# Eight experts of a two-layer network: 96 slots on four 32-column tiles with unsplit fp32 weights, in place of 128 slots with weights split in two

## The chip, the cores and the metric

One core of a Trainium2 chip runs the whole program. TensorE (PE) multiplies, VectorE (DVE), ScalarE (ACT) and GpSimd (POOL) do the element-wise work, SyncE (SP) issues nearly all loads. PSUM has eight banks, ps[0] to ps[7], each 128 partitions of 512 fp32 numbers. The metric is the device time of one execution in microseconds; less is better. TensorE's clock has two levels, 1.2 and 2.4 GHz, and the profile shows which of them was granted as a share of the higher.

## What is computed

The input is 256 tokens of width 1024 in fp32, the depth is two layers. Layer 0 has a gated MLP mixer and a dense SwiGLU block, layer 1 attention with forget gates and a block of eight experts; each layer has two layer norms and ends with a gated embedding. What matters here is the block of experts:

```python
logits = (x @ w_router).astype(jnp.float32)
top_vals, top_idx = lax.top_k(logits, TOP_K)            # TOP_K = 2 of N_EXPERTS = 8
weights = jax.nn.softmax(top_vals, axis=-1)
combine = jnp.sum(jax.nn.one_hot(top_idx, N_EXPERTS) * weights[..., None], axis=-2)
out = jnp.zeros_like(x)
for e in range(N_EXPERTS):
    out = out + combine[..., e:e + 1] * swiglu(x, w_gate[e], w_up[e], w_down[e])
# swiglu(x, g, u, d) = (silu(x @ g) * (x @ u)) @ d, with g, u of 1024 x 3584 and d of 3584 x 1024
```

One expert's weights are 3 x 1024 x 3584 fp32 numbers, 44.04 MB (42 loads of 1 MiB); the eight have 352.3 MB.

## The kernel before

The weights of every stage come in granules of 1 MiB: 128 partitions of four times 512 numbers. `gate` and `up` have 1024 input rows, so 512 of their output columns are two granules (`half` 0 and 1); of `down` 256 rows are a granule. SP loads granule g into slot g % 6 of `raw` (`load`, `wait_load`), when the granule six before it has been split. ScalarE rounds it to `wh` (line 538 in loops, 532 elsewhere), VectorE writes the rest, `raw - wh`, to `wl` (line 858, 853), each with three slots; at a few places GpSimd does (line 502). The product of two fp32 operands is then three matmuls (`mm3`), rounded by rounded, rounded by rest and rest by rounded, which all stand on one line, `mm`, 1372. The semaphores `hi`, `lo` and `used` of a stream count granules that are rounded, split and read.

The experts take their tokens by slots. After the router, VectorE ranks each expert's tokens, and `sel` marks which token has which of 128 slots. TensorE gathers the expert's tokens with `xh`, `xl` (the two parts of the stream h) against `sel`: 32 matmuls of 128 columns into banks 4 and 5, from which ScalarE and VectorE make `xeh` and `xel`. An expert has seven blocks of 512 hidden columns. For each block TensorE does gate into bank 0 and up into bank 1 (24 matmuls of 512 columns each), ScalarE the silu `sg`, VectorE the product `hb`, TensorE turns it (`hidden_turn`, line 1820, four transposes), ScalarE and VectorE split it to `bth` and `btl`, and `expert_down` adds into banks 2 and 3, always one block late. In the first block stand also the scatter of the expert before (its output scaled by the slots' weights, split to `ysh`, `ysl`, and spread with `sel_t` into banks 4 to 7, which VectorE adds to `acc`) and the transposes of the next selection. Near its end the expert gathers the tokens of the next. The order on each engine is written out in the code; nothing is scheduled by a planner. The seven blocks are a loop on each engine inside the loop over experts. If an expert had more than 128 tokens (`cnt_i`), all eight would be run once more for the tokens beyond.

Behind the loop the last expert is scattered, the layer norm follows (`norm`, with the centring on line 896), and then the embedding's gate (`ple`), whose weights are a second stream of four granules: ScalarE rounds them on line 532, GpSimd subtracts the first two on line 502.

## Time and profile before

| | us |
|---|---|
| median of 3 runs (1660.43 to 1660.86) | 1660.54 |
| the profiled execution | 1658.83 |
| its span, from the first to the last instruction | 1657.0 |
| TensorE busy, of the span | 1598.1 |
| VectorE busy | 1284.6 |
| ScalarE busy | 1027.1 |
| GpSimd busy | 41.3 |

The experts' loop takes up the stretch from about 612 to 1607 us. The page lists busy time by engine, then the span in forty slices of 41.4 us, with TensorE's granted clock and the rate of the loads; then the costliest groups of instructions by line. A matmul's record is longer than the time it holds the engine, since the next one starts while it is still running out: how long one holds the engine is read from start to start. Busy times are joined where records overlap. The DMA share of a stretch is the mean busy share of the core's 16 DMA engines; a little over 1 is possible, as packets overlap.

### The profile page before, as it was taken

How to read it: one execution, taken by the hardware profiler on the slowest of the kernel's cores; microseconds unless marked ns; L12 is line 12 of the kernel's file. 1: busy time of each engine (PE TensorE's matmuls, PEld its weight loads, DVE VectorE, ACT ScalarE, POOL GpSimd, SP SyncE). 2: the span in 40 equal slices, each digit the busy share in tenths (PEclk: the TensorE clock that was granted, in tenths of full speed). 3: DMA queues.
4: the chain of work that ended last, by engine and by line, in shares of the span. 5: the costliest groups of instructions: out<-in, count | busy, mean ns of one | idle time of the engine just before them, and what ended most of it. 6: DMA issues, size and time to landing. Idle time of an engine off the chain costs nothing.

```text
span 1657.0 us, 20954 instructions
## 1 busy us (share of the span) xinstructions
PE 1598.1 (96%) x7543; PEld 1327.3 (80%) x7543; DVE 1284.6 (78%) x1060; ACT 1027.1 (62%) x837; POOL 41.3 (2%) x47
## 2 busy tenths in 40 slices
PE   7999999998999979999999999999999999999986
PEld 6887788887788868888888888888888888888865
DVE  5776555557745579889889889889889889889887
ACT  4433543444445457777777777777777777777762
POOL 3011000001000010000000000000000000000011
PEclk9999999999999979999999999999999999999998
DMA  9864555463453219999999999999999999989970
GB/s 368 294 263 132 183 198 182 166 214 127 161 201 102 77 51 361 368 336 356 371 337 361 376 327 352 381 330 351 379 334 352 379 333 366 379 316 368 365 280 26
DMA packets 194867, 464.09 MB, mean 280 GB/s; under 512 B 7456, under 2 KB 7472, under 8 KB 194320
## 3 DMA queue, kind: packets, MB, share of 16 engines
q1 hardware_dynamic: 192448, 453.01, 75.1%
q0 software_dynamic: 2384, 10.60, 1.6%
q8 instruction: 24, 0.39, 0.1%
q14 instruction: 11, 0.09, 0.0%
HBM read 462.53 MB, written 1.05 MB: 280 GB/s over the span
## 4 chain that ended last, share of the span: by engine, by line
PE 87%; DVE 7%; issue 3%; ACT 2%; DMA 1%; ACTq 0%; DVEq 0%
PE ps L1372 83%; DVE wl L858 2%; PE ps L1820 1%; PE ps L1389 1%; DVE acc L896 1%; DVE acc L1301 1%; ACT wh L538 1%; DVE htl L868 0%; DMA ws_raw<-in_gm_w_s_dram 0%; DVE stats L905 0%; PE ps L1700 0%; DVE ysl L1291 0%; ACT L538 0%; PE ps L1721 0%; PE ps L1592 0%
## 5 line engine op out<-in xcount | busy, mean ns | idle before, releaser
L858 DVE TENSOR_TENSOR wl<-raw,wh 128x2048 fp32r<-128x2048 f32 x372 | 844.8, 2288 | 132.1 <-ACT wh L538 131.7
L538 ACT CAST wh<-raw 128x2048 fp32r<-128x2048 f32 x372 | 712.6, 1917 | 263.2 <-PE ps L1372 263.1
L1372 PE MATMUL ps<-wh,xeh 128*128 128x512 f32 x896 | 355.0, 396 | 1.9 <-DVE wl L858 1.9
L1372 PE MATMUL ps<-wh,xel 128*128 128x512 f32 x896 | 350.0, 391 | 0.0
L1372 PE MATMUL ps<-wl,xeh 128*128 128x512 f32 x896 | 349.5, 390 | 0.0
L1372 PE MATMUL ps<-wh,hth 128*128 128x512 f32 x608 | 243.2, 400 | 8.7 <-DVE htl L868 4.4
L1372 PE MATMUL ps<-wl,hth 128*128 128x512 f32 x608 | 239.9, 395 | 0.0
L1372 PE MATMUL ps<-wh,htl 128*128 128x512 f32 x608 | 239.5, 394 | 0.0
L1372 PE MATMUL ps<-wh,bth 128*128 128x512 f32 x560 | 218.7, 391 | 1.8 <-DVE btl L868 1.6
L1372 PE MATMUL ps<-wh,btl 128*128 128x512 f32 x560 | 218.0, 389 | 0.0
L1372 PE MATMUL ps<-wl,bth 128*128 128x512 f32 x560 | 217.9, 389 | 0.0
L1372 PEld LDWEIGHTS ps<-wh,xeh 128*128 128x128 f32 x896 | 168.7, 188 | 35.9 <-DVE wl L858 2.5
L1372 PEld LDWEIGHTS ps<-wh,xel 128*128 128x128 f32 x896 | 168.5, 188 | 35.9
L1372 PEld LDWEIGHTS ps<-wl,xeh 128*128 128x128 f32 x896 | 168.8, 188 | 33.6
L853 DVE TENSOR_TENSOR wl<-raw,wh 128x2048 fp32r<-128x2048 f32 x52 | 118.7, 2291 | 82.7 <-ACT wh L532 82.6
L1372 PEld LDWEIGHTS ps<-wh,hth 128*128 128x128 f32 x608 | 116.4, 191 | 33.8 <-DVE htl L868 7.8
L532 ACT CAST wh<-raw 128x2048 fp32r<-128x2048 f32 x56 | 106.4, 1908 | 55.0 <-PE ps L1372 54.6
L1372 PEld LDWEIGHTS ps<-wh,htl 128*128 128x128 f32 x608 | 116.2, 191 | 24.9
L1372 PEld LDWEIGHTS ps<-wl,hth 128*128 128x128 f32 x608 | 116.5, 192 | 23.5
L1372 PEld LDWEIGHTS ps<-wh,bth 128*128 128x128 f32 x560 | 105.2, 188 | 24.0 <-DVE btl L868 1.8
L1372 PEld LDWEIGHTS ps<-wh,btl 128*128 128x128 f32 x560 | 105.1, 188 | 22.1
L1372 PEld LDWEIGHTS ps<-wl,bth 128*128 128x128 f32 x560 | 105.2, 188 | 21.6
(233 smaller groups left out, 1100.1 us busy)
## 6 DMA issues: line engine op xcount, KB each, us to landing
raw<-in_moe_w_gate_dram SPq DMA_DIRECT2D x114, 1024.0 KB, 6.9
raw<-in_moe_w_up_dram SPq DMA_DIRECT2D x112, 1024.0 KB, 7.0
raw<-in_moe_w_down_dram SPq DMA_DIRECT2D x112, 1024.0 KB, 6.3
raw<-in_gm_w_in_dram SPq DMA_DIRECT2D x14, 1024.0 KB, 14.6
raw<-in_ffn_w_gate_dram SPq DMA_DIRECT2D x14, 1024.0 KB, 5.0
raw<-in_ffn_w_up_dram SPq DMA_DIRECT2D x14, 1024.0 KB, 5.9
raw<-in_ffn_w_down_dram SPq DMA_DIRECT2D x14, 1024.0 KB, 4.8
raw<-in_fox_w_in_dram SPq DMA_DIRECT2D x12, 1024.0 KB, 5.1
```

The costliest lines, as they stand in the source:

```text
L532: nc.scalar.copy(wh[:, ss], raw[:, slot]).then_inc(st["hi"], 1)
L538: nc.scalar.copy(wh[:, gs % SPL], raw[:, gs % RAW]).then_inc(s0["hi"], 1)
L853: nc.vector.tensor_tensor(wl[:, ss], raw[:, slot], wh[:, ss].bitcast(F32), ALU.subtract)\
L858: nc.vector.tensor_tensor(wl[:, gs % SPL], raw[:, gs % RAW], wh[:, gs % SPL].bitcast(F32), ALU.subtract).then_inc(s0["lo"], 1)
L896: return nc.vector.scalar_tensor_tensor(out=t[:, m, part], in0=t[:, m, part], scalar=mv[:, m, 0:1], in1=gain, op0=ALU.subtract, op1=ALU.mult)
L1301: nc.vector.tensor_tensor(part, part, ps[4 + i][:, :], ALU.add).then_inc(sc_added, 1)
L1372: return nc.tensor.matmul(o, a, b, start=start, stop=stop)
L1389: last = nc.tensor.transpose(ps[6 + n % 2][:, c * P:(c + 1) * P], src, ident[:, :])
L1820: last = nc.tensor.transpose(ps[6][:, c * P:(c + 1) * P], hb[:, 0, c * P:(c + 1) * P], ident[:, :])
```

## The change

Four things change, all for the experts.

Slots: an expert has 96 instead of 128 (`CAP`); if one had more than 96 tokens, all eight would be run in two more rounds (`ROUNDS` is 3).

Matmuls: the weights are used as they land, in plain fp32, as the moving operand. The stationary operand is 32 tokens by 128 rows, so a matmul uses 32 of the array's 128 columns and writes 32 partitions of PSUM: four tiles, told apart by the output's partitions. A chunk of weights is 128 rows of 1024 output columns (512 of gate and the same 512 of up, or 1024 of down), in four quarters q of 256. Tiles 0 to 2 have token groups 0 to 2 for the first three quarters, tile 3 has the fourth quarter for all three groups. `PIECES` lists (tile, quarter, number of quarters): three matmuls of two quarters, 512 columns, and six of one, 256 columns. Gate stands in the first and up in the second half of each quarter, so both come from two neighbouring slots of the ring. Banks 0 and 1 take gate and up, 2 and 3 the output; partitions 96 to 127 hold the fourth quarter folded.

Loads: for the experts `raw`, the slots of `wh` and `wl` (now one tile, `split`) and the place of `hth` and `htl` are one ring of 14 slots. Nothing is split, so a slot is free once TensorE has read it.

Around: all experts' tokens are gathered once ahead of the loop (`every`, 384 columns at a time, copied to `xt`; `expert_x` copies one expert's part to `xe`). The output is no longer weighted by slot before the scatter; `add_weighted` weights by token. `unfold` brings the folded quarter back by way of `y_fold`. The three roundings of the last gate's weights stand ahead of the last `unfold` on ScalarE. The loop over blocks is unrolled inside the loop over experts.

```diff
+RING = 14
+CAP = 96
+G3 = 32
...
-    G_TAIL = G_MOE + NE * G_EXP + 2
-    assert G_EXP % RAW == 0 and G_BLK % SPL == 0 and G_BLK == RAW
+    CYC = G_EXP // RING
+    ROUNDS = -(-S // CAP)
+    NQ = CAP * 4
+    assert G_EXP % RING == 0 and RING == RAW + 2 * SPL + 2 and ROUNDS * CAP >= S and CAP == 3 * G3
+    RING_SLOT = (4, 5, 0, 1, 2, 3, 8, 9, 10, 11, 6, 7, 12, 13)
+    GX_BANK = (0, 1, 4, 5, 6, 7, 0, 1, 4, 5, 6, 7, 4, 5, 6, 7)
 
     LAST_BANKS = (4, 5, 0, 1)
+    SC_BANK = (5, 6, 7, 3)
+    PIECES = ((0, 0, 2), (1, 0, 2), (2, 0, 2), (3, 0, 1), (3, 1, 1), (0, 2, 1), (1, 2, 1), (2, 2, 1), (3, 2, 1))
...
+    h = keep("h", [P, T, D])
+    ring, _ = at("ring", [P, RING, 4, W], F32, cursor[0])
     raw = keep("raw", [P, RAW, 4, W])
-    wh = keep("wh", [P, SPL, 4, W], F32R)
-    wl = keep("wl", [P, SPL, 4, W], F32R)
-    h = keep("h", [P, T, D])
+    split = keep("split", [P, SPL, 2, 4, W], F32R)
...
+        for idx in range(G_EXP):
+            if idx < RAW:
+                sp.wait_ge(streams[0]["lo"], G_MOE - RAW + 1 + idx)
+            elif idx < RING - 2:
+                sp.wait_ge(streams[0]["used"], G_MOE - (1 if idx < RING - 4 else 0))
+            elif idx < RING:
+                sp.wait_ge(gx_full, 2 * KD)
+            else:
+                sp.wait_ge(streams[0]["used"], G_MOE + idx - RING + 1)
+            ring_load(idx, ring_source(idx, 0))
...
+        def unfold(ready, hi, fold, done):
+            act.wait_ge(s0["used"], ready)
+            nc.scalar.copy(ysh[0:CAP, 0:W], ps[2][0:CAP, :]).then_inc(hi, 1)
+            nc.scalar.copy(ysh[0:CAP, W:W + 2 * P], ps[3][0:CAP, 0:2 * P])
+            for q in range(3):
+                nc.scalar.copy(y_fold[q * G3:(q + 1) * G3, :], ps[2 + q // 2][CAP:P, q % 2 * 2 * P:(q % 2 + 1) * 2 * P])\
+                    .then_inc(fold, 1)
+            act.wait_ge(fold, done)
+            nc.scalar.copy(ysh[0:CAP, W + 2 * P:D], y_fold[0:CAP, :]).then_inc(hi, 1)
...
+        for n in range(SPL):
+            round_hi(n, 1)
+        unfold(USED_TAIL + G_EXP, last_hi, last_folded, 3)
...
+                def hidden(j):
+                    n = dve.snap(e * (2 * NJ) + (2 * j + 1))
+                    dve.wait_ge(e_silu, n)
+                    nc.vector.tensor_tensor(m_hb[:, 0:2 * P].rearrange("p (q n) -> p q n", n=P),
+                                            ps[0][:, :].rearrange("p (q x) -> p q x", x=2 * P)[:, :, P:2 * P],
+                                            m_sg[:, 0:2 * P].rearrange("p (q n) -> p q n", n=P), ALU.mult)
+                    dve.wait_ge(e_silu, n + 1)
+                    nc.vector.tensor_tensor(m_hb[:, 2 * P:NQ], ps[1][:, P:2 * P], m_sg[:, 2 * P:NQ], ALU.mult)\
+                        .then_inc(e_hid, 1)
...
+        def gather(done, at_e):
 
             for half in range(2):
-                for c in range(4):
-                    last = mm(ps[2 + half][:, c * P:(c + 1) * P], zeros[:, :], zeros[:, :], c == 0, c == 3)
-            return last
-        def gather(n):
-            pe.wait_ge(sel_ready, n * (T + 1) - 1)
-            for q in range(2):
-                for c in range(4):
-                    k = slice((4 * q + c) * P, (4 * q + c + 1) * P)
-                    o = ps[4 + q][:, c * P:(c + 1) * P]
+                pe.wait_ge(every_ready, at_e + half)
+                for k in range(KD):
+                    n = half * KD + k
+                    before = [b for b in range(n) if GX_BANK[b] == GX_BANK[n]]
+                    if before:
+                        b = before[-1]
+                        pe.wait_ge((gx_act, gx_dve)[b % 2], done * KD + (b // 2 + 1))
+                    o = ps[GX_BANK[n]][:, 0:NQ]
                     for m in range(T):
-                        mm(o, xh[:, m, k], sel[:, m, :], m == 0, False)
-                        last = mm(o, xl[:, m, k], sel[:, m, :], False, m == T - 1)
-                last.then_inc(gx_full, 1)
+                        one = every[:, m, 4 * half:4 * half + 4, :].rearrange("p e s -> p (e s)")
+                        mm(o, xh[:, m, k * P:(k + 1) * P], one, m == 0, False)
+                        last = mm(o, xl[:, m, k * P:(k + 1) * P], one, False, m == T - 1)
+                    last.then_inc(gx_full, 1)
...
+                def gate_up(j):
                     for half in range(2):
-                        if gathered is not None:
-                            pe.wait_ge(gx_lo, gathered - (1 - half))
-                        pe.wait_ge(s0["lo"], gv + (half + 1))
+                        idx = gu_at(j) + 2 * half
+                        slot = landed(idx)
+                        assert landed(idx + 1) == slot + 1
                         for c in range(4):
                             k = 4 * half + c
-                            last = mm3(ps[bank][:, :], xeh[:, k, :], xel[:, k, :], (gs + half) % SPL, c, k == 0,
-                                       k == KD - 1)
-                        last.then_inc(s0["used"], 1)
-                def hidden_turn(n):
-                    pe.wait_ge(e_hid, n)
-                    for c in range(4):
-                        last = nc.tensor.transpose(ps[6][:, c * P:(c + 1) * P], hb[:, 0, c * P:(c + 1) * P],
+                            for t, q, n in PIECES:
+                                grp, n0 = (t, q) if t < 3 else (q, 3)
+                                o = ps[q // 2][t * G3:(t + 1) * G3, q % 2 * 2 * P:(q % 2 + n) * 2 * P]
+                                both = ring[:, slot:slot + 2, c, n0 * P:(n0 + n) * P]
+                                last = mm(o.rearrange("p (q x n) -> p q x n", q=n, x=2),
+                                          xe[:, k, grp * G3:(grp + 1) * G3],
+                                          both.rearrange("p x (q n) -> p q x n", q=n), k == 0 and q != 1,
+                                          k == KD - 1 and (n == 2 or q != 0))
+                        last.then_inc(s0["used"], 2)
...
+                def down(j, k):
+                    if k == 0:
+                        pe.wait_ge(bt_ready, pe.snap(e * NJ + (j + 1)))
+                    slot = landed(down_at(j) + k)
+                    for kk in range(2):
+                        c = 2 * k + kk
+                        for t, q, n in PIECES:
+                            grp, n0 = (t, q) if t < 3 else (q, 3)
+                            tok = (m_bt[:, j % 2, c, grp * G3:(grp + 1) * G3] if c < 3
+                                   else m_bt[:, j % 2, grp, CAP:P])
+                            last = mm(ps[2 + q // 2][t * G3:(t + 1) * G3, q % 2 * 2 * P:(q % 2 + n) * 2 * P], tok,
+                                      ring[:, slot, 2 * kk + n0 // 2, n0 % 2 * 2 * P:(n0 % 2 + n) * 2 * P],
+                                      j == 0 and c == 0 and q != 1, j == NJ - 1 and c == 3 and (n == 2 or q != 0))
+                    last.then_inc(s0["used"], 1)
...
+                pe.wait_ge(xe_ready, xe_before(r, e1))
+                gate_up(0)
+                pe.wait_ge(gx_act, gx_before(r))
+                pe.wait_ge(gx_dve, gx_before(r))
+                pe.wait_ge(st_copied, e1)
+                scatter()
+                hidden_turn(0)
                 for j in range(1, NJ):
-                    gj = pe.snap(g0 + j * G_BLK)
-                    ej = pe.snap(e * NJ + j)
-                    pe.wait_ge(e_silu, ej)
-                    gate_or_up(gj - 2, G_MOE - 2, 0)
-                    hidden_turn(ej)
-                    gate_or_up(gj, G_MOE, 1)
-                    expert_down(ej, gj + 2, G_MOE + 2, j == 1, False)
-                hidden_turn(e1 * NJ)
-                gather(e + (rnd_no + 2))
-                expert_down(e1 * NJ, g0 + (G_EXP - 2), G_MOE - 2, False, True)
+                    gate_up(j)
```

The first place is TensorE's work at the start of an expert: its first matmuls, and where the scatter begins. Before, word for word (`wh`, `wl` the split weights, `xeh`, `xel` the split tokens, bank 0 for gate):

```order
L1810 ISA [waits gx_lo]
L1372 MATMUL ps0<-wh_50,xeh_123 128x512 [waits lo_split0]
L1372 MATMUL ps0<-wl_51,xeh_123 128x512
L1372 MATMUL ps0<-wh_50,xel_124 128x512
...
L1372 MATMUL ps4<-ysh_62,sel_t_126 128x512 [waits ys_lo]
L1372 MATMUL ps4<-ysl_127,sel_t_126 128x512
...
L1372 MATMUL ps1<-wh_50,xeh_123 128x512 [waits lo_split0]
```

and now (`ring` the weights as loaded, `xe` the tokens; banks 0 and 1 each hold quarters of gate and up):

```order
L1822 ISA [waits xe_ready]
L1401 MATMUL ps0<-ring_50,xe_64 32x512 [waits ring_landed1,ring_landed0]
L1401 MATMUL ps0<-ring_50,xe_64 32x512 x2
L1401 MATMUL ps0<-ring_50,xe_64 32x256 x2
L1401 MATMUL ps1<-ring_50,xe_64 32x256 x4
...
L1873 ISA [waits st_copied,gx_dve,gx_act]
L1401 MATMUL ps5<-ysh_68,sel_t_67 128x512 [waits y_lo]
L1401 MATMUL ps5<-ysl_69,sel_t_67 128x512
...
L1845 MATMUL ps4<-ident_71,m_hb_128 128x128 [waits e_hid]
```

The wait for split weights has become one for two landed loads, three matmuls of 128 columns of weights and 512 of stream have become nine smaller ones, each on a quarter of the array, and the scatter now has gate and up ahead of it instead of gate alone.

The second place is ScalarE's work behind the loop over experts. Before (`ysh` is the last expert's output, line 532 rounds the last gate's weights, `std` belongs to the norm):

```order
L757 ACTIVATE ysh<-ps,wslot 128x512 x2
L532 CAST wh<-raw 128x2048 [waits raw_landed2_0,lo_split0]
L555 ACT_TABLE_LOAD
L555 ACTIVATE std<-var 128x1 [waits ln_var1]
L532 CAST wh<-raw 128x2048 [waits raw_landed2_1]
L547 CAST hth<-ps 128x4x128 [waits tp_filled1] x2
L532 CAST wh<-raw 128x2048 [waits raw_landed2_2]
```

and now (`split` takes the rounded weights):

```order
L583 CAST split<-raw 128x2048 [waits used0,raw_landed2_0]
L583 CAST split<-raw 128x2048 [waits used0,raw_landed2_1]
L583 CAST split<-raw 128x2048 [waits used0,raw_landed2_2]
L814 CAST ysh<-ps 96x512 [waits used0]
L815 CAST ysh<-ps 96x256
L817 COPY y_fold<-ps 32x256 x3
L820 CAST ysh<-y_fold 96x256 [waits last_folded]
L606 ACT_TABLE_LOAD
L606 ACTIVATE std<-var 128x1 [waits ln_var1]
```

The three roundings, for whose results GpSimd's two subtractions wait, have moved from between the steps of the norm to the front, and the output is copied in six instructions instead of two.

## Rows read from the trace of the kernel before

**Rows 1.** The page: TensorE's busy time, and GB/s in 40 slices.

```profile
PE 1598.1 (96%) x7543; PEld 1327.3 (80%) x7543; DVE 1284.6 (78%) x1060; ACT 1027.1 (62%) x837; POOL 41.3 (2%) x47
GB/s 368 294 263 132 183 198 182 166 214 127 161 201 102 77 51 361 368 336 356 371 337 361 376 327 352 381 330 351 379 334 352 379 333 366 379 316 368 365 280 26
```

**Rows 2.** Busy times by stretch: length, busy by engine, clock, DMA share, GB/s.

```profile
5.00:60.00 55.00, 50.27 (x221) 40.95 (x221) 35.49 (x36) 26.30 (x25) 9.14 (x15) 1.00 1.04 390
660.00:665.00 5.00, 5.00 (x24) 4.14 (x23) 4.25 (x3) 3.39 (x3) 0.00 (x0) 1.00 1.03 407
875.40:999.60 124.20, 123.92 (x578) 103.12 (x578) 108.68 (x69) 92.40 (x65) 0.00 (x0) 1.00 0.96 355
```

**Rows 3.** The chain of waits: start, us on the chain, what.

```profile
859.62 1.57 issue
...
881.69 16.37 PE ps L1372 x72
...
983.82 1.57 issue
```

**Rows 4.** Timeline of TensorE, a hidden turn and the gather: start, us, instruction.

```profile
852.28 0.60 PE L1820 MATMUL ps<-ident,hb 128*128 128x128 f32 x4
...
852.89 0.28 PE L1372 MATMUL ps<-sel,xh 128*128 128x128 f32 x1
853.00 0.28 PE L1372 MATMUL ps<-sel,xl 128*128 128x128 f32 x1
```

**Rows 5.** Groups by line and form, TensorE: busy us, mean ns.

```profile
L1820 PE MATMUL ps<-ident,hb 128*128 128x128 f32 x224 | 33.5, 271 | 0.0
L1372 PE MATMUL ps<-ysh,sel_t 128*128 128x512 f32 x36 | 14.2, 395 | 2.8 <-DVE ysl L1291 2.8
```

**Rows 6.** Plain fp32 matmuls: min/median/max ns of one; a run on the timeline.

```profile
L1372 PE MATMUL ps<-v,ws_t x32: 377/379/483, 95.9 to 122.4; 128*128 128x256 f32 x32
...
95.93 1.89 PE L1372 MATMUL ps<-v,ws_t 128*128 128x256 f32 x8
```

**Rows 7.** Timeline, the router's matmuls with eight columns of weights.

```profile
591.40 0.22 PE L1372 MATMUL ps<-hth,wrl 128*8 128x128 f32 x1
...
591.46 0.22 PE L1372 MATMUL ps<-htl,wrh 128*8 128x128 f32 x1
```

**Rows 8.** Timeline, a matmul and the weight load for the next.

```profile
845.02 0.39 PE L1372 MATMUL ps<-wl,xeh 128*128 128x512 f32 x1
845.02 0.19 PEld L1372 LDWEIGHTS ps<-wh,xel 128*128 128x128 f32 x1
```

**Rows 9.** Timeline, silu on ScalarE and the product on VectorE.

```profile
620.38 0.60 ACT L783 ACTIVATE sg<-ps 128x512 f32<-128x512 f32 x1
...
848.50 0.68 DVE L1322 TENSOR_TENSOR hb<-ps,sg 128x512 f32<-128x512 f32 x1
```

**Rows 10.** Timeline ahead of the loop: selection, first gather matmul, first gate matmuls.

```profile
603.17 0.48 DVE L1221 TENSOR_SCALAR sel<-iota,slots 128x128 fp32r<-128x128 f32 x2
...
603.80 0.45 PE L1372 MATMUL ps<-sel,xh 128*128 128x128 f32 x1 [1.48 <-DVE sel L1221]
...
612.36 0.73 PE L1372 MATMUL ps<-wh,xeh 128*128 128x512 f32 x1
...
613.32 0.63 PE L1372 MATMUL ps<-wh,xel 128*128 128x512 f32 x1
613.75 0.63 PE L1372 MATMUL ps<-wh,xeh 128*128 128x512 f32 x1
```

**Rows 11.** Timeline behind the loop: output copies, GpSimd's subtractions, centring.

```profile
1608.17 1.26 ACT L757 ACTIVATE ysh<-ps,wslot 128x512 fp32r<-128x512 f32 x2 [2.05 <-issue]
...
1611.31 9.44 POOL L502 TENSOR_TENSOR wl<-raw,wh 128x2048 fp32r<-128x2048 f32 x2 [1011.03 <-ACT wh L532]
...
1613.69 7.60 DVE L896 SCALAR_TENSOR_TENSOR acc<-acc,mv,par_b 128x512 f32<-128x512 f32 x2
...
1628.09 1.53 DVE L896 SCALAR_TENSOR_TENSOR acc<-acc,mv,par_b 128x512 f32<-128x512 f32 x2
```

More of the change, by code:

```diff
@@ new lines, in _ @@
+        gathered(0)
+        experts(None)
+        act.wait_ge(route_ready, 1)
+        with act.If(act.value_load(cnt_i[0:1, 0:1], min_val=0, max_val=S) > CAP):
+            with act.Fori(1, ROUNDS) as r:
+                act.wait_ge(s0["used"], act.snap(G_MOE + r * (NE * G_EXP)))
+                for m in range(T):
+                    nc.scalar.copy(xh[:, m, :], h[:, m, :]).then_inc(xh_ready, 1)
+                gathered(r)
+                experts(r)
+            act.wait_ge(s0["used"], USED_ALL)
@@ new lines, in scatter_part, with experts, landed @@
+            return mm(ps[bank][:, :], sel_t[0:CAP, tok], ysl[0:CAP, part], False, True)
+        def experts(r):
+            with pe.Fori(0, NE) as i:
+                e = i if r is None else pe.snap(r * NE + i)
+                e1 = pe.snap(e + 1)
+                lands = [pe.snap(e * (16 * CYC) + 16 * (c + 1)) for c in range(CYC)]
+                def landed(idx):
+                    pe.wait_ge(ring_landed[idx % RING], lands[idx // RING])
+                    return RING_SLOT[idx % RING]
+                def gate_up(j):
```

449 lines of the change are left out of this document (209 added, 240 removed).

## The prediction

> **What bounds the kernel now.** I read the page first, for the whole: TensorE is busy in 96% of the span, and from the sixteenth to the thirty-eighth of forty slices the loads move 316 to 381 GB/s [rows 1]. So the kernel's last 1000 us, the eight experts, press on two resources, and which of them ends last has to be read from that stage. Next I took the busy times of one whole expert: TensorE 123.92 of 124.20 us at the full clock, VectorE 108.68, ScalarE 92.40, the DMA engines at 0.96 of their time with 355 GB/s [rows 2]. Then the chain of waits: from the start of one expert to that of the next 124.20 us pass (859.62 to 983.82; 124.17 over several), and inside an expert 72 matmuls of 512 columns take 16.37 us, 227.4 ns each [rows 3]. TensorE's own work adds up: an expert has 28 granules of gate and up and 14 of down, 12 matmuls each, so 504 × 227.4 ns = 114.6 us; 28 turns of the hidden tile at 0.11 us ((0.60 − 0.27) / 3) are 3.1 us and 32 gather matmuls, 0.11 us apart, 3.5 us [rows 4, 5]; eight scatter matmuls (the 36 rows of ysh and as many of ysl serve nine scatters [rows 5]) 1.8 us; the transposes and weighting of the selection 0.7 us. That is 123.7 of 124.17: TensorE paces the experts without stalls, and splitting the weights on ScalarE and VectorE is covered work.
>
> **The change, part by part.** Times below are of the profiled execution, whose own time is 1658.83 us with a span of 1657.0; the median of the runs shown, 1660.54, lies 1.7 above it, and I move both by the same difference.
>
> *Rounds.* Slots fall from 128 to 96; an expert with over 96 tokens would cost two more rounds of all weights. The reference's router, worked out on its inputs, gives the experts 81, 56, 68, 64, 60, 56, 69 and 58 tokens: one round, as before.
>
> *The matmuls.* In place of six matmuls of 512 columns per chunk of 1024 output columns (6 × 227.4 = 1364 ns) stand nine unsplit fp32 ones, 3072 columns in all, on four tiles of 32 array columns. The trace has plain fp32 matmuls: v with ws_t, 256 columns. The program has 16 of them, the trace 32 records, so each is issued as two, and eight records one after the other take 1.89 us, of which the last is 0.379 to its end: (1.89 − 0.379) / 7 = 216 ns per record, 432 ns per 256 columns [rows 6]. A chunk is twelve such pieces. Nothing in this trace runs on column tiles, so the price is bounded: all four at once 12 / 4 × 432 = 1296 ns, none 12 × 432 = 5184 ns. I take the lower end, since the pieces are cut so that each tile gets 768 columns, and since what else could pace them is shorter: a matmul with a small weight load follows another after 60 ns [rows 7], so 18 records need 1080 ns, and a weight load runs beside the matmul before it (both start at 845.02) [rows 8]. 84 chunks × 1.296 = 108.9 us.
>
> *The rest of an expert on TensorE.* Scatter stays at 1.8 us; 21 turns instead of 28 are 2.3; two selection transposes 0.2; the gather leaves the loop. Seven times per expert the array changes from four tiles to the whole and back; if each of 14 changes lets the pipeline run empty, it costs the part of a record that isn't streaming, 379 − 216 = 163 ns, 2.3 us in all (least: nothing). The loop's body grows to some 3000 records, and its back branch falls on the engine that bounds; ScalarE shows 1.57 us of issue there, TensorE itself none [rows 3]; I take half, 0.8. Sum: 108.9 + 1.8 + 2.3 + 0.2 + 2.3 + 0.8 = 116.3 us an expert, 7.9 less than now.
>
> *Waits inside.* After gate and up of block 0 the hidden tile needs silu and product; at 512 columns these are 0.60 and 0.68 us [rows 9], here 384, with the hand-overs some 1.5 us. The 1.8 us of scatter hide it; later blocks have a whole down granule, 2.6 us. The unfolding of the fourth quarter (six ScalarE copies, some 2.2 us) lies beside gate and up of block 0, 10.4 us. No engine but TensorE is near its limit once the split is gone.
>
> *The loads.* An expert is 44.04 MB; in 116.3 us that asks for 379 GB/s. The ring holds 14 MB ahead when the loop starts, so over all eight 337.6 MB must arrive in 930 us, 363 GB/s. The queue gave 390 over 55 us at the kernel's start and 407 in one stretch of 5 us [rows 2], so I let TensorE stay the bound. The Trainium skill puts the HBM limit of one core at about 358 GB/s (DMA: Bandwidth & Descriptors, Specifications); by it an expert could not fall below 123 us. The 390 speaks against that; what it would do is rival 2.
>
> *Ahead of the loop.* All gathers now stand here: 64 matmuls of 384 columns where 32 of 128 and eight clearing ones stood. They began at 603.80 [rows 10]; two more small VectorE steps and selections three times as wide (0.24 us each now) make it 604.65. The clock is then at its lower level: a 512-column matmul takes 427 ns (613.32 to 613.75), so 384 columns 320 ns, until about 615.2. 33 fit; the other 31 at 0.75 × 227 = 171 ns end at 620.5, the copies out of PSUM beside them. The first expert starts at 620.7 instead of 612.36, but no longer has six matmuls at the lower clock (1.2 us).
>
> *Behind the loop.* Before: 612.36 + 8 × 124.17 + 1.2 = 1606.9; after: 620.7 + 8 × 116.3 = 1551.1: −55.8 us. Then comes a stall that the change moves by the way. VectorE's first two centring operations took 7.60 us, the next two 1.53; GpSimd's two subtractions ran from 1611.31 for 9.44 us beside the first [rows 11]. Now the three roundings that release them stand ahead of ScalarE's last copies. They can start after the last hidden tile's copy, when about 7 us of down matmuls remain; with 1.9 us for a rounding and 4.7 for each subtraction GpSimd is done about 4 us after the experts' end, before the centring, which comes 6 us after: −6.1. It can still hold the subtraction on y_fold, which reads two SBUF tiles, by 1.5, and the longer unfolding costs 0.9. Sum −3.7.
>
> 1658.83 − 55.8 − 3.7 = 1599.3; on the median, **1601 us**.
>
> **Rivals.** *1, strict order.* Both records of an fp32 matmul go to one tile. If a record that waits for its tile holds back those for other tiles, each second record blocks the queue: laying the nine matmuls out so, a chunk takes 13 steps of 216 ns, 2.81 us, and the eight experts 8 × 84 × 1.51 = 1016 us more: 2617 us, slower. In this trace records always start in program order, but all use one tile, so it neither shows nor excludes it. It decides as soon as a chunk takes over 1.384 us (1.296 + 59.5 / 672), where the whole gain is spent. The Trainium skill says that matmuls start and end in strict program order, also across tiles (TensorE: Matmul & The Clock Gate, Packing small matmuls): that is this rival's rule; it gives 2.38 times for three column tiles as well, from which I estimate a chunk of 1.63 us and a time of some 1828.
>
> *2, the loads.* If 355 GB/s, what the experts' stretch shows, is all that this mix of rows gives, 337.6 MB need 952 us from 620.7, and the loop ends at 1575 with its last granule: 1625 us. Against it: those 355 were asked for by a TensorE that never waited.
>
> *3, shared streams.* The 512-column matmuls of now take 227 ns where the clock of 2.4 GHz would give 213, at half the clock just 427: something at the full clock costs 6.6%. If four fp32 streams pay it too, a chunk is 1.365 us: 1647 us. The same effect at 1.384 us would be no change.
>
> *4, bare weight loads.* If the load for a tile isn't hidden behind that tile's own stream, tile 3, with six loads per chunk, each a quarter of the 0.11 us that part two gather matmuls with 128 columns of weights [rows 4], adds 0.16 us: 1.456 us per chunk and 1601 + 108 = 1709 us, slower. Against it is the overlap in rows 8, on a whole array.
>
> **How the numbers follow.** Forecast 0.50 (own range 1572, with free changes of tiling and a free branch, to 1625); rival 2 0.10; rival 3 0.11; its version without change 0.05; rival 4 0.10; rival 1, or anything above 1712, 0.14. The range 1572 to 1712 leaves out rival 1 and some edges, 2 in 10. Faster by over 0.2% (about what can be told from no change here): 0.50 + 0.10 + 0.11 = 0.71; same 0.05; slower 0.24.
>
> **What would show it.** Right: records of 32-row matmuls that overlap fourfold, 1.30 us from chunk to chunk; experts 116 us apart; the first at 621; VectorE and ScalarE nearly idle; centring at the end 1.5 us. Rival 1 shows pairs with two tiles running and a period of 240 us; rival 2 TensorE waiting for ring loads; 3 and 4 longer chunks without any wait. The forecast is wrong if a chunk takes over 1.33 us or TensorE waits for loads.

## The result: 6 us faster instead of 60

The changed kernel takes 1654.98 us (median of five runs, 1652.16 to 1657.42) against 1660.8 for the kernel before on the same chip: a ratio of 0.9965 (0.9952 to 0.9979). That is 0.35% faster, where 3.6% were forecast (1601 us). The profiled execution took 1657.42 us, and the working in it is compared with the 1599.3 us of the forecast on that basis.

The page of the changed kernel first: span, busy time by engine, one line of the DMA queues (packets, MB, share of 16 engines), and the costliest group.

```profile
span 1655.4 us, 34464 instructions
...
PE 1557.2 (94%) x15287; PEld 1104.8 (67%) x15287; DVE 487.5 (29%) x732; ACT 387.5 (23%) x573; POOL 40.9 (2%) x46
...
q8 instruction: 137, 2.24, 0.5%
...
L1401 PE MATMUL ps<-ring,xe 128*32 128x256 f32 (+1 forms) x8064 | 611.8, 460 | 46.5 <-issue 46.5
```

VectorE and ScalarE are nearly free, as they should be. But TensorE, which bounds the kernel, is busy 94% of the span, less than the 96% of [rows 1], and ahead of its ring matmuls it stood idle for 46.5 us with nothing to wait for: "issue", no load and no semaphore. Now the same line of the queues in the page of the kernel before:

```profile
q8 instruction: 24, 0.39, 0.1%
```

The change has turned 24 packets of instructions into 137, of 16 KB each. Where the idle time lies is read from the chain of waits of the changed kernel (start, length, what), at the ends of the first and the fifth expert:

```profile
734.71 5.11 issue
739.82 2.78 PE ps L1401 x11
742.60 0.81 issue
743.41 11.48 PE ps L1401 x94
...
769.01 15.68 PE ps L1401 x144
785.17 15.68 PE ps L1401 x144
...
1231.00 5.23 issue
1236.23 2.78 PE ps L1401 x11
1239.01 1.35 issue
1240.36 13.71 PE ps L1401 x93
```

Inside an expert all is as forecast: a block of 12 chunks takes 15.68 us, 1.307 us per chunk (forecast 1.296, and six of the 227.4 ns matmuls of [rows 3] before, 1.364). The next block starts 16.16 us after this one. At the end of each expert but the last, where TensorE branches back, three things follow one another. TensorE stands still for 5.07 to 5.63 us; it runs a few matmuls; it stands still again for 0.73 to 2.45 us. The first gaps add up to 36.5 us, the second to 10.0. The third part shows in the busy times by stretch of the changed kernel (columns as in [rows 2]; the last three are the clock, the DMA share and GB/s):

```profile
619.30:734.71 115.41, 115.41 (x1544) 74.21 (x1543) 9.98 (x26) 13.60 (x31) 0.00 (x0) 1.00 1.00 378
...
740.00:745.00 5.00, 4.19 (x40) 1.88 (x39) 0.00 (x0) 0.00 (x0) 0.00 (x0) 0.69 0.35 131
...
1361.00:1364.00 3.00, 2.00 (x14) 1.03 (x18) 0.00 (x0) 0.00 (x0) 0.00 (x0) 0.50 0.99 386
1364.00:1367.00 3.00, 0.78 (x7) 0.00 (x0) 0.00 (x0) 0.00 (x0) 0.00 (x0) 0.50 0.27 100
1367.00:1370.00 3.00, 2.77 (x22) 1.50 (x25) 0.00 (x0) 0.00 (x0) 0.00 (x0) 0.50 0.04 12
```

The first expert, which has no branch ahead of it, takes 115.41 us at full clock without a stall. The granted clock falls to 0.50 while TensorE stands still, and is 0.50 for 3 to 10 us, longer at the later boundaries. From 619.30 to the last down matmul's end at 1609.73 are 990.4 us, eight times 115.4 are 923.3: the seven boundaries cost 67.1 us, 9.6 each, of which 46.5 are the gaps and 20.6 the slow restart. A boundary costs from 7.6 us (the first) to 11.2 (the sixth). The whole shortfall lies there.

Instructions are fetched through the DMA engines, so each fetch has a place in time. In steps of half a microsecond, the queue q8 moves one packet about every 9 us while an expert runs, and at the first boundary one in each of those from 735.0, 736.5, 741.0 and 744.5. TensorE starts again 3.3 us after the second and, for good, 2.4 us after the third.

### The profile page after: what moved, and what is told of

The parts are those of the page before. It is cut to its first block, busy times and chain, and to the rows that moved or that the text cites. A ratio compares the mean times of both kernels' runs of the same rounds, so it can differ in the third digit from the quotient of the medians.

```text
span 1655.4 us, 34464 instructions
## 1 busy us (share of the span) xinstructions
PE 1557.2 (94%) x15287; PEld 1104.8 (67%) x15287; DVE 487.5 (29%) x732; ACT 387.5 (23%) x573; POOL 40.9 (2%) x46
## 4 chain that ended last, share of the span: by engine, by line
PE 91%; DVE 4%; issue 3%; ACT 1%; POOL 0%; POOLq 0%; DVEq 0%; ACTq 0%
PE ps L1401 87%; PE ps L1845 2%; PE ps L1418 1%; DVE acc L924 1%; DVE htl L896 1%; DVE stats L933 0%; PE ps L1729 0%; PE ps L1750 0%; PE ps L1621 0%; DVE h L929 0%; DVE split L881 0%; ACT hth L598 0%; ACT split L583 0%; DVE acc L1339 0%; DVE eqk L1279 0%
## 5 line engine op out<-in xcount | busy, mean ns | idle before, releaser
L1401 PE MATMUL ps<-ring,xe 128*32 128x256 f32 (+1 forms) x8064 | 611.8, 460 | 46.5 <-issue 46.5
L1401 PEld LDWEIGHTS ps<-ring,xe 128*32 128x32 f32 x8064 | 380.3, 112 | 267.5 <-issue 72.5
L1401 PE MATMUL ps<-split,hth 128*128 128x512 f32 x1216 | 385.7, 399 | 8.7 <-DVE htl L896 4.5
L1401 PE MATMUL ps<-ring,m_bt 128*32 128x256 f32 (+1 forms) x4032 | 311.1, 451 | 0.0
L1401 PEld LDWEIGHTS ps<-split,hth 128*128 128x128 f32 x1216 | 231.7, 192 | 57.8 <-DVE htl L896 7.8
L1401 PEld LDWEIGHTS ps<-ring,m_bt 128*32 128x32 f32 x4032 | 185.2, 110 | 99.8 <-issue 8.2
L1401 PE MATMUL ps<-split,htl 128*128 128x512 f32 x608 | 240.2, 395 | 0.0
L881 DVE TENSOR_TENSOR split<-raw,split 128x2048 fp32r<-128x2048 f32 x50 | 114.1, 2291 | 82.9 <-ACT split L583 82.8
L1401 PEld LDWEIGHTS ps<-split,htl 128*128 128x128 f32 x608 | 116.8, 192 | 25.1
L583 ACT CAST split<-raw 128x2048 fp32r<-128x2048 f32 x54 | 102.5, 1909 | 56.1 <-PE ps L1401 55.1
L886 DVE TENSOR_TENSOR split<-raw,split 128x2048 fp32r<-128x2048 f32 x36 | 82.0, 2291 | 34.6 <-ACT split L589 34.6
L589 ACT CAST split<-raw 128x2048 fp32r<-128x2048 f32 x36 | 68.5, 1921 | 90.9 <-PE ps L1401 90.9
L1845 PEld LDWEIGHTS ps<-ident,m_hb 128*128 128x128 f32 x168 | 18.1, 141 | 20.8 <-issue 19.8
```

Source lines behind the costliest of these rows:

```text
L583: nc.scalar.copy(split[:, ss, 0], raw[:, slot]).then_inc(st["hi"], 1)
L589: nc.scalar.copy(split[:, gs % SPL, 0], raw[:, gs % RAW]).then_inc(s0["hi"], 1)
L881: nc.vector.tensor_tensor(split[:, ss, 1], raw[:, slot], split[:, ss, 0].bitcast(F32), ALU.subtract)\
L886: nc.vector.tensor_tensor(split[:, gs % SPL, 1], raw[:, gs % RAW], split[:, gs % SPL, 0].bitcast(F32), ALU.subtract).then_inc(s0["lo"], 1)
L1401: return nc.tensor.matmul(o, a, b, start=start, stop=stop)
L1845: last = nc.tensor.transpose(ps[4][:, c * P:(c + 1) * P], m_hb[:, c * P:(c + 1) * P], ident[:, :])
```

## The experiments

*The theory (A):* the expert's body of TensorE instructions is now longer than what the engine holds. The back branch then has to fetch its target anew, which takes some 7 us; the records already queued cover only part of that, as they now last 73 ns each (1.307 us for 18). The rivals: instructions don't arrive fast enough in general (B), loads bind and the gap is where it shows (L), a hand-over at the expert's end (C). Two readings of (A) part later on: A2, a body that the engine can hold is never fetched again, and A1, every branch fetches, and only queued records cover it.

### The loop written out

```diff
-            with pe.Fori(0, NE) as i:
-                e = i if r is None else pe.snap(r * NE + i)
+            def one(i):
+                e = i if r is None else sn(r * NE + i)
...
+            if r is None:
+                for i in range(NE):
+                    one(i)
```

> The changed kernel with TensorE's loop over the eight experts written out (no back branch there; every matmul, wait and order as in the changed kernel; the loop of the unused further rounds stays a loop). Theory A (after each back branch TensorE's instructions arrive late by a fixed latency of some 7 us, and the records still queued cover only part of it: 32 records at 73 ns are 2.3 us, so about 5.1 us show): the seven gaps of 5.1 to 5.6 us, the second gaps of 0.7 to 2.4 us and the stretches at half clock behind them go, 67.1 us in all; experts 115.4 to 116 us apart, last down matmul at about 1543, time about 1655 - 67 = 1588 us (1583 to 1600). Rival B (TensorE's instruction supply does not keep up with 13.8 matmul and weight-load records per us over a whole expert, and the gap at the expert's end is only where the shortage shows): gaps come back spread over the experts, experts 120 us or more apart, time 1625 or more. Rival L (the loads bind once the gaps are gone, since 44.04 MB in 115.4 us ask for 382 GB/s, and the gaps gave the loads time): TensorE waits for ring loads, at 360 GB/s 122 us an expert, time 1625 to 1635. Rival C (the gap comes from a semaphore hand-over at the expert's end that the profile calls issue): gaps stay at 5 us, time 1655.

Measured: 1587.19 us (1585.76 to 1589.81), ratio to before 0.9557 (0.9543 to 0.9570). This is the version that beats both kernels, by 4.4% and by 4.1%. Its chain of waits over the first boundary:

```profile
725.49 20.31 PE ps L1401 x176
745.80 0.33 PE ps L1848 x3
746.14 13.09 PE ps L1401 x120
```

Its busy times from the start of one expert's second block to that of the next:

```profile
875.14:990.36 115.22, 115.22 (x1548) 75.28 (x1551) 9.42 (x25) 12.41 (x31) 0.00 (x0) 1.00 1.01 384
```

And the instruction queue in its page:

```profile
q8 instruction: 116, 1.90, 0.4%
```

No issue piece is left: down matmuls of one expert and gate matmuls of the next are one piece of 20.31 us. The experts are 115.22 us apart at full clock. Nearly as many instruction packets (116; with the loop there are 137, 3 more for each of seven branches) cost nothing when they are fetched in a row, so rival B falls; the loads give 384 GB/s and TensorE waits for none, so L falls; the hand-overs are all still there, so C falls. The forecast of 67 us from the boundaries' sum hit to within 1 us (1655 - 1587 = 68).

### The same done to the kernel before

```diff
-            with pe.Fori(rnd_no * NE, (rnd_no + 1) * NE) as e:
+            def one(e):
...
+            if rnd_no == 0:
+                for e in range(NE):
+                    one(e)
```

> The kernel before with TensorE's loop over the eight experts written out (the loop over blocks inside it stays). Theory A: the queued records of 512 columns, 227 ns each, cover the latency in the kernel before (32 x 227 ns = 7.3 us), so nothing changes: ratio 1.000 within 0.2%. Rival D (each back branch of an outer loop costs some 5 us in any kernel, and the kernel before pays it in a place where the trace does not show it): seven of them gone, some 35 us faster, 1625 us.

Measured: 1660.26 us, ratio 0.9997 (0.9988 to 1.0006). Nothing changes, so the branch was free there, and the gain of the first experiment is no gain of written-out loops as such. But this does not say why it was free. The reason that I had given, cover by long records, is tested by the next groups.

### More work ahead of the branch

```diff
                 for k in range(2):
                     down(NJ - 1, k)
+                for _ in range(4):
+                    mm(ps[7][:, :], ident[:, :], h[:, 0, 0:W], True, True)
```

> The changed kernel with four more fp32 matmuls of 512 columns at the end of each expert's TensorE instructions, ahead of the back branch, into bank 7, which nobody reads then (eight records of about 427 ns, 3.4 us more work an expert; the kernel's result does not change). Theory A: the last records ahead of the branch now take 8 x (427 - 73) = 2.8 us longer, so 5.1 us of gap become about 2.3; the time changes little (+3.4 - 2.8 an expert, less where the half clock goes). Rival C and any cause that starts when TensorE is done with its work: the gap stays 5.1 to 5.6 us and the time grows by 8 x 3.4 = 27 us.

> As the kernel with four more matmuls, with eight (sixteen records of 427 ns, 6.8 us more work an expert). Theory A: 16 x (427 - 73) = 5.7 us more cover, the gap is 0 to 0.5 us, the clock does not fall at the start of an expert any more; the time stays within 10 us of the changed kernel's (more work 6.8 an expert, gap, second gap and half clock gone). If the queue holds fewer than sixteen such records the gap stays at what that many cover, for 8 records 2.3 us. Rival C: the gap stays at 5.1 to 5.6 us, the time grows by 54 us.

Measured: 1647.18 us with four, 1652.17 with eight (one run each). Chains of waits at the first boundary, with four matmuls:

```profile
738.79 1.39 issue
740.18 1.49 PE ps L1401 x11
741.67 3.62 issue
745.29 11.48 PE ps L1401 x93
```

and with eight:

```profile
734.71 7.00 PE ps L1401 x24
741.71 2.66 issue
744.37 13.17 PE ps L1401 x92
```

Some 27 us of work were added (8 x 3.4), and with four matmuls the kernel took 8 us less than the changed one's median, in one run. With four, the first gap is 1.37 to 1.86 us at all seven boundaries (2.3 expected); with eight it is gone, and the piece of 7.00 us runs from the filling through into the next expert. So the latency starts when the branch is read, not when TensorE's work ends, and queued work hides it: C falls a second time. The second gap is not hidden by work ahead of the branch (1.76 to 3.62 us with four, 0.53 to 2.66 with eight): it must have another cause.

With four matmuls a gap is left, and yet the clock stays up, as the busy times of the same stretch as above show:

```profile
740.00:745.00 5.00, 1.49 (x17) 0.73 (x18) 0.00 (x0) 0.00 (x0) 0.00 (x0) 1.00 0.57 217
```

The 17 records take 1.49 us at clock 1.00 where they took 2.78 before, and the clock falls at one of the seven boundaries instead of all. That is where the gain comes from. From the first ring matmul to the last down matmul's end pass 979.7 us instead of 990.4: 24 of added work and 26.7 of gaps (19.8 less), and the slow restart is down from 20.6 to some 6.

### A short body, and a long one for the kernel before

```diff
-    PIECES = ((0, 0, 2), (1, 0, 2), (2, 0, 2), (3, 0, 1), (3, 1, 1), (0, 2, 1), (1, 2, 1), (2, 2, 1), (3, 2, 1))
+    PIECES = ((0, 0, 2), (1, 0, 2), (2, 0, 2), (3, 0, 1))
```

> The changed kernel with four matmuls per chunk instead of nine (three of 512 columns and one of 256; the other five pieces of every chunk are left out, so a part of each expert's output is missing), and with the loads of experts 1 to 7 cut to a quarter of each granule so that they can't bind. The back branch stays. An expert's TensorE instructions are then some 84 x 4 x 4 + 200 = 1550 where the changed kernel has some 3500 (14 packets of 256 on the instruction queue) and the kernel before some 1250; a chunk takes 864 ns, 8 records, 108 ns each. Theory A2 (a body that the engine can hold stays held, as in the kernel before, whose instruction queue moves nothing between 728 and 1604 us; only a body that is too long is fetched anew in every pass): no packet on the instruction queue after the first pass or two, no gap at the end of an expert (under 0.5 us). Theory A1 (each back branch fetches its target anew, and only the records in the queue cover it: 32 x 108 ns = 3.5 us of 7.4): a gap of 3 to 4.5 us at each end, and packets in every pass.

Measured: 1301.88 us. What the DMA queues moved from 700 to 1240 us in this kernel, all of them:

```profile
q1 hardware_dynamic: 130160, 78.60, 48.1%
q14 instruction: 3, 0.02, 0.0%
```

Its chain of waits over the ends of two experts:

```profile
775.31 14.21 PE ps L1405 x78
...
853.81 14.21 PE ps L1405 x78
```

The queue q8, whose packets the changed kernel shows at TensorE's restarts, has no line: over more than six experts not one packet. (q14 has 11 packets in the kernel before too.) And there is no gap: each end lies inside one piece of 14.21 us. With records of 108 ns, half as long as in the kernel before, cover alone would have left 3 us or more by my figures. The loads are cut to a quarter here as well, which alone shortens the latency (see the experiment on the loads below); with that, and the cover worked out next, some 2 us would still be left (6.6 - 2.4 - 19 x 0.108). Neither a gap nor a packet is there, so A2 holds: a body of some 1500 instructions stays in the engine. The kernel before is the same case, from 735 to 1600 us:

```profile
q1 hardware_dynamic: 129392, 306.80, 96.2%
issues: line engine op xcount, KB each, median us to landing
```

Then the opposite, a kernel before whose body is too long:

```diff
+            with pe.Fori(rnd_no * (NE // 2), (rnd_no + 1) * (NE // 2)) as pair:
+                for n in range(2):
+                    one(pe.snap(pair * 2 + n))
```

> The kernel before with two experts in each pass of TensorE's loop (four passes; same matmuls, order and waits). The body grows from some 1250 to some 2500 instructions. Theory A2: if 2500 are more than the engine holds, the instruction queue moves about five packets per expert all the time, and each of three back branches brings the latency of some 7.4 us, which 32 queued records of 227 ns cover (7.3 us): gaps of 0 to 1 us, total under 3 us, time the same within 0.2%. If 2500 are held, no packets and no change. Rival (the latency shows whatever the length of the queued records): 3 x 5 us or more, 1675 us or more.

Measured: 1666.92 us, ratio 1.0037 (1.0026 to 1.0049). The first of three boundaries in its timeline:

```profile
861.03 0.39 PE L1372 MATMUL ps<-wl,bth 128*128 128x512 f32 x1
861.25 0.39 PE L1372 MATMUL ps<-wh,btl 128*128 128x512 f32 x1
864.32 0.79 PE L1372 MATMUL ps<-wh,xeh 128*128 128x512 f32 x1 [2.68 <-issue]
```

And its busy times behind the gap:

```profile
864.32:867.50 3.18, 3.18 (x8) 2.51 (x9) 2.79 (x3) 0.93 (x2) 0.00 (x0) 0.51 1.06 407
```

2500 instructions are not held: 65 packets instead of 24, and the kernel before gets the same fault, gaps of 2.68, 1.85 and 2.35 us and half the clock for 3 us. My expectation of 0 to 1 us and no change was a miss, and it sizes the cover. If n records are queued when the branch is read, the gap is the latency less n times a record: 5.2 us at 73 ns and 2.3 at 227 give n = 19 and a latency of 6.6 us, an estimate from two means, which takes the fetch to be equally slow in both kernels. I had assumed 32 and 7.3. The filled loop tests it: eight filling records of 0.43 us and eleven of 73 ns would leave 2.4 us of the 6.6, and 1.4 to 1.9 were left, so the estimate is good to about 1 us.

Between 1500 and 2500 instructions, then, lies what TensorE holds. The Trainium skill (Runtime: NRT & Kernel Launch, Instruction fetch mechanics) says that TensorE's instruction memory takes 2048 instructions, refilled in sequence in blocks of 256, and that a taken branch stalls for a DMA fetch if its target isn't in the current window of two pages. The traces agree with the 2048 and the blocks: 16 KB per packet, free in sequence, held at 1500, a stall at 2500. They don't agree with two pages, which are 512 instructions: the branch to a body of 1250 or 1500 costs nothing, and here the measurement decides. By the rule on branches, had I weighed it, the 0.8 us would have been a fetch.

### The second gap, and the weights beside the fetch

```diff
+        for _ in range(20):
+            mm(ps[7][:, 0:1], ident[:, :], h[:, 0, 0:1], True, True)
         gather(0, 1)
         experts(None)
```

> The changed kernel with twenty fp32 matmuls of one column each ahead of the gather, where TensorE waits for the selection, into a bank that nobody reads then: some 80 instructions, which shift the place of the loop's body in the packets of 256 instructions. Theory A (the second gap of 0.7 to 2.5 us behind the first 17 records of an expert is the wait for the next packet, since the loop's first packet holds only what stands up to its end, some 50 instructions): the body now starts near the front of a packet, the second gap goes or shrinks under 0.3 us and the start is not chopped; first gap as before 5 to 5.6 us; 7 x 1.5 to 2.5 = 10 to 17 us less, time 1638 to 1645. Rival (the second gap belongs to the start itself, as a slow restart of the engine): it stays behind 17 records, time 1655.

Measured: 1647.13 us (1641.96 to 1648.38), ratio 0.9914 (0.9893 to 0.9936). The chain at the first boundary:

```profile
740.08 4.63 issue
744.71 14.69 PE ps L1401 x104
```

The second gap is gone at all seven boundaries, and nothing in the loop changed but its place, 80 instructions further on. So it was the wait for the next packet: the packet with the loop's head held only its first 17 records. The first gap is 4.57 to 4.64 us, less than the 5 to 5.6 expected, for a reason that wasn't tested.

The gain of 7.9 us in the medians (11.0 between the profiled executions) is the difference of two larger numbers. From the first ring matmul to the last down matmul's end pass 974.0 us instead of 990.4: 10.0 from the second gap, 4.2 from the first, 2.2 from the restart. But the twenty added matmuls take 8.7 us at the lower clock ahead of the gather, longer than the wait that they were to fill, and the first ring matmul starts at 624.66 instead of 619.30.

```diff
-                    ring_load(idx, source)
+                    ring_load(idx, source, True)
```

> The changed kernel with the loads of experts 1 to 7 cut to a quarter of each granule (three quarters of their weights are not loaded, so their output is that of stale weights); all matmuls as they are. The DMA engines are then three quarters idle in the experts' stretch. If the first gap is the plain latency of a fetch, it stays at 4.5 to 5.6 us and the time at about 1650. If the fetch waits behind weights in the DMA engines, the gap shrinks to 1 to 3 us and the time to 1625 to 1640.

(With `True`, the first quarter of each row of a granule is loaded.) Measured: 1623.09 us. The same boundary:

```profile
732.98 2.63 issue
735.61 1.49 PE ps L1405 x11
737.10 1.14 issue
```

The first gap is 2.45 to 3.07 us instead of 5.07 to 5.63: with the DMA engines mostly idle, some 2.4 us of the latency go (one run). So they are what the weights beside it cost the fetch; whether by a longer queue or a slower transfer isn't told apart. About as much stays, and the boundaries cost still 5 us each (1623 - 1587 over 7).

### Fewer branches, other cuts and orders, the tail

```diff
+                with pe.Fori(0, NE // 2) as pair:
+                    for n in range(2):
+                        one(pe.snap(pair * 2 + n))
```

> The changed kernel with two experts in each of four passes of TensorE's loop: the body is still fetched anew (some 7000 instructions), but there are three back branches instead of seven. Theory A (each back branch costs 9.6 us and nothing else does): 1655 - 4 x 9.6 = 1617 us (1612 to 1622), and the ends of the first, third, fifth and seventh expert without a gap. Rival (the cost is that of fetching itself, in proportion to the instructions, 137 packets): time above 1640.

Measured: 1618.63 us (1618.42 to 1621.63). Its chain has no gap between experts 1 and 2, one between 2 and 3:

```profile
727.76 17.40 PE ps L1401 x158
...
850.90 4.70 issue
855.59 2.78 PE ps L1401 x11
858.37 2.46 issue
```

Seven branches cost 67.8 us over the written-out loop, three 31.4: 9.7 and 10.5 each. The cost goes with the branches, not with the packets (124).

```diff
+    PIECES = tuple((t, q, 1) for q in range(3) for t in range(4))
```

> The kernel with TensorE's loop written out, with twelve matmuls of 256 columns per chunk (every quarter on every tile) instead of nine: the same 3072 columns in 24 records instead of 18. Theory P (the streams pace a chunk: three quarters on each tile, 3 x 432 ns): 1.30 to 1.31 us per chunk as with nine, time 1588. Theory R (records are issued one at least 60 ns after the other, the figure of the router's matmuls): 24 x 60 ns = 1.44 us per chunk, 672 x 0.133 = 89 us more: 1677 us.

Measured: 1588.69 us (1585.99 to 1589.56); a block takes the same 15.68 us with 288 records where it had 216. The busy times over one expert:

```profile
760.82:876.03 115.21, 115.21 (x2052) 68.78 (x2055) 9.42 (x25) 12.41 (x31) 0.00 (x0) 1.00 1.01 385
```

Theory R falls: 24 records in 1.307 us are 54 ns each, so the 60 ns of [rows 7] were that stage's pace and no floor. The cut into nine matmuls instead of twelve buys nothing in a written-out loop.

```diff
+    PIECES = ((0, 0, 2), (0, 2, 1), (1, 0, 2), (1, 2, 1), (2, 0, 2), (2, 2, 1), (3, 0, 1), (3, 1, 1), (3, 2, 1))
```

> The kernel with TensorE's loop written out, with the same nine matmuls per chunk in another order: all of tile 0, then all of tile 1, tile 2, tile 3 (0-0, 1-1, 2-2, 3-3-3 instead of 0 1 2 3 3 0 1 2 3). Theory O (records start in the order of the program, and one that waits for its tile holds back all behind it): tile 0's second matmul waits for the first, so the tiles overlap only where one ends and the next begins. Laid out in steps of 216 ns for a record of 256 columns, each tile has six steps, and two neighbours share one or two, so a chunk takes some 18 to 21 steps, 3.9 to 4.5 us instead of 1.31, time 3300 to 3700 us. Theory W (the engine lets a record for a free tile pass one that waits, from a window of some length): 1.31 us per chunk or little more, time 1588 to 1650.

Measured: 1592.91 us (one run). A block in its chain of waits:

```profile
647.09 15.73 PE ps L1401 x144
```

15.73 instead of 15.68 us: the order of the tiles hardly matters. Two matmuls for tile 0 in a row don't hold back those for tile 1. The trace shows the records out of the program's order: at 700.833, 700.865 and 700.895 us start three of 512 columns and at 700.928 one of 256, while in the program the two records of one 512-column matmul are followed by two of 256. So it is in the changed kernel too: six records of 512 columns stand in a row there, and after three (700.895, 700.902, 700.908) come two of 256 (700.941, 701.155) before the next of 512 (701.325). The Trainium skill says that matmuls start and end in strict order of the program, also across tiles (TensorE: Matmul & The Clock Gate, Packing small matmuls); by that rule this kernel would take over 3300 us. The measurement decides against it here, for four tiles of 32 columns and fp32. How far ahead a record can start wasn't tried; and that it is the engine that changes the order, and not the compiler, rests on the code, which writes the order out.

```diff
-        for n in range(SPL):
-            round_hi(n, 1)
         unfold(USED_TAIL + G_EXP, last_hi, last_folded, 3)
+        for n in range(SPL):
+            round_hi(n, 1)
```

> The kernel with TensorE's loop written out, with the three roundings of the last gate's weights behind ScalarE's unfolding of the last expert, where the kernel before had them behind its copies. If the moved roundings took the stall out of VectorE's first centring, as the forecast has it (-6.1 us by 7.60 - 1.53), the stall comes back: first two centring operations 7 to 8 us again, span end minus last down matmul 51 to 52 us instead of 45.6, time 4 to 6 us more than 1587. Rival (the stall went with the weighting of the output or the smaller copies): tail 45.6 us, no change.

Measured: 1593.77 us (1589.07 to 1594.61), against 1587.19 for the written-out loop in another group of runs. Timeline behind the loop, roundings late (L924 is the first centring):

```profile
1545.66 9.48 POOL L551 TENSOR_TENSOR split<-raw,split 128x2048 fp32r<-128x2048 f32 x2 [943.68 <-ACT split L583]
1550.00 5.68 DVE L924 SCALAR_TENSOR_TENSOR acc<-acc,mv,par_b 128x512 f32<-128x512 f32 x2
```

and with the roundings ahead, as in the change:

```profile
1535.47 9.18 POOL L551 TENSOR_TENSOR split<-raw,split 128x2048 fp32r<-128x2048 f32 x2 [934.84 <-ACT split L583]
1548.18 1.53 DVE L924 SCALAR_TENSOR_TENSOR acc<-acc,mv,par_b 128x512 f32<-128x512 f32 x2
```

GpSimd's two subtractions lie beside the centring in the one and are done 3.5 us before it in the other. The stall comes back (5.68 instead of 1.53 us), and the tail with it: 1591.5 - 1541.3 = 50.2 us instead of 45.6. So the moved roundings took it out. Of the 6.0 us between the two profiled executions the tail makes 4.6; the rest lies ahead of it, and the two were taken in different groups of runs.

## Why the prediction was wrong, step by step

*The failed step* is one term of the sum: "The loop's body grows to some 3000 records, and its back branch falls on the engine that bounds; ScalarE shows 1.57 us of issue there, TensorE itself none [rows 3]; I take half, 0.8." The place was right and the size wrong by a factor of twelve: 9.6 us for each of seven boundaries, 67.1 us for the 6.4 of the sum. It took its price from another engine, and from the kernel before, where the branch is free because that body is held. No upper bound was worked out for it, and none of the four rivals was built on it. The profile had the hint: the page of the kernel before gives 24 packets on the instruction queue for the whole program, and none of them lies between 735 and 1600 us, so nothing was fetched anew in the loop. I did not read it. The signs that I had named for a wrong forecast, a chunk over 1.33 us or TensorE waiting for loads, both stayed away; of the signs for a right one, experts 116 us apart failed (123.0 to 126.6).

*The chunk.* Forecast 1.296 us at fourfold overlap, measured 1.307. Rivals 1, 3 and 4 (2.81, 1.365, 1.456) fall with it.

*The rest of an expert.* 115.5 us without the branch, measured 115.41. That is close by luck: 84 chunks took 0.9 us more than forecast (109.8), the rest 1.0 less (5.6 instead of 6.6). The changes of tiling were too dear in the sum: between two blocks, three turns and two changes take 0.48 us (16.16 - 15.68), where 0.33 + 0.33 were allowed.

*The start.* First gather matmul 604.65, measured 606.29; first ring matmul 620.7, measured 619.30. Two small errors against each other, as the clock was full from 610.0 and not from 615.

*The loads.* TensorE was to stay the bound at 363 GB/s. It never waits for a ring slot, and with the gaps gone the loads hold 384 GB/s over an expert, so rival 2's 355 was what was asked for and no limit. The Trainium skill gives 358 GB/s as one core's HBM limit, half of a stack's 716 (DMA: Bandwidth & Descriptors, Specifications). Here, with one core at work, it is exceeded: the written-out loop loads at 384 GB/s over seven experts.

*The tail.* Forecast -3.7 us, measured -4.4: from the last down matmul to the end of the span 45.7 us (1609.7 to 1655.4) where it was 50.1. GpSimd's part was shown by the last experiment.

*The sum.* On the profiled basis: start -1.4, eight experts without branches -0.7, branches +60.7, behind the loop -0.5, together +58.1 to 1599.3, which is 1657.4.

The wide range (1572 to 1712) held the time, thanks to the rivals, but the forecast's own range (1572 to 1625) did not. That the kernel came out faster by over 0.2%, to which I gave 0.71, is luck: a loss of 60.7 us that none of the cases had left 0.35% of the gain.

One sentence ahead of the prediction is wrong: the seven blocks are a loop inside the loop over experts on SP, ScalarE and VectorE, while on TensorE they were already written out in the kernel before (line 1845). So its body had some 1250 instructions, not the few hundred of a loop over blocks; the changed one has some 3100 (12 packets of 256 per expert when written out), and not the 3500 of one expectation.

## What to carry to other kernels

Count the instructions of a loop's body on the engine that bounds before making it longer, and look at the packets of its instruction queue: in these kernels none during the loop went with a free branch, and a steady stream with a fetch at each back branch. Where a branch fetches, write the loop out, or put more iterations in each pass; the cost goes with the number of branches. A price for something that the trace of before doesn't show needs its upper bound worked out and a rival of its own, above all on the engine without slack, since shorter matmuls both make more instructions and hide less of their arrival.

## What was not expected of the hardware

- A back branch of TensorE to a body of 3100 instructions costs 9.6 us: 5.1 to 5.6 of waiting for the fetch (2.4 of them behind weights in the DMA engines), 0.7 to 2.5 for the next packet when the loop's head stands near the end of one, and 2.9 on average of slow restart, with a granted clock of 0.50 for 3 to 10 us. A body of 1500 costs nothing.
- Adding 3.4 us of useless matmuls ahead of each such branch made the kernel 8 us faster (one run): a gap of 1.4 to 1.9 us in place of 5.1 to 5.6 left the clock at 1.00 at six of seven boundaries.
- Four 32-column tiles run fp32 matmuls fourfold with 18 or 24 records per 1.307 us and in either order of the tiles, and their records start out of the program's order.
